# First K tiles on scaled tokens, with the shift's constant added as K leaves PSUM

**Profile.** How to read it: one execution, slowest core, us unless ns; L and a number is a source line. 1 busy time by engine, 2 the same in 40 slices (tenths; PEclk the granted TensorE clock), 3 DMA queues, 4 the chain that set the end, 5 groups by cost and what they waited for, 6 DMA issues and landing times.

```text
span 864.0 us, 12909 instructions; the slowest of 8 cores (851.3 to 864.0 us)
## 1 busy us (share of the span) xinstructions
PE 793.2 (92%) x4676; PEld 690.0 (80%) x4676; DVE 472.7 (55%) x611; ACT 302.7 (35%) x466; POOL 237.8 (28%) x162
## 2 busy tenths in 40 slices
PE   4869998999899997889999999999998989799996
PEld 2438997898798996889996786877876889699882
DVE  3875524893574655246446585575668543495002
ACT  4652311222541132433375175283483233210001
POOL 0033111311255222410246328228156245000000
PEclk9979999999999998999999999999999999999998
DMA  8992438247723547533331034151220435999930
GB/s 266 336 312 68 122 116 236 63 123 224 208 94 123 171 152 230 167 134 112 96 100 47 22 102 146 50 144 76 74 74 0 143 98 139 313 328 315 340 122 25
DMA packets 35162, 129.85 MB, mean 150 GB/s; under 512 B 3842, under 2 KB 5514, under 8 KB 33948
## 3 DMA queue, kind: packets, MB, share of 16 engines
q1 hardware_dynamic: 34524, 123.78, 46.0%
q10 hardware_dynamic: 576, 5.24, 1.9%
HBM read 116.95 MB, written 12.06 MB: 149 GB/s over the span
## 4 chain that ended last, share of the span: by engine, by line
PE 54%; DVE 18%; DMA 10%; ACT 5%; DVEq 5%; issue 5%; POOL 2%; ACTq 1%; POOLq 1%; SPq 0%
PE ps L773 8%; PE ps L775 8%; PE ps L774 8%; PE ps L1160 7%; PE ps L1075 6%; DMA ada<-in_ada_w 5%; PE ps L1082 3%; PE ps L1190 3%; DMA w_raw<-in_tiles 3%; PE ps L872 2%; DVE acc L1577 2%; DVE dn L1920 2%; PE ps L1173 2%; DVEq L1904 2%; DVE k_t L1671 1%
## 5 line engine op out<-in xcount | busy, mean ns | idle before, releaser
L462 POOL TENSOR_TENSOR w_lo<-w_raw,w_hi 128x1024 fp32r<-128x1024 f32 x66 | 169.0, 2568 | 426.3 <-ACT w_hi L1211 422.7
L1211 ACT ACTIVATE w_hi<-w_raw 128x1024 fp32r<-128x1024 f32 x74 | 76.4, 1054 | 66.5 <-DMA w_raw<-in_tiles 50.8
L773 PE MATMUL ps<-hw,w_hi 128*128 128x368 f32 (+1 forms) x256 | 89.9, 351 | 10.5 <-POOL w_lo L462 9.9
L773 PE MATMUL ps<-w_hi,h_hi 128*128 128x256 f32 (+1 forms) x320 | 91.6, 286 | 0.0
L775 PE MATMUL ps<-w_hi,h_lo 128*128 128x256 f32 (+1 forms) x320 | 91.1, 285 | 0.0
L774 PE MATMUL ps<-w_lo,h_hi 128*128 128x256 f32 (+1 forms) x320 | 91.0, 284 | 0.0
L774 PE MATMUL ps<-hw,w_hi 128*128 128x368 f32 (+1 forms) x256 | 86.9, 339 | 0.0
L775 PE MATMUL ps<-hw,w_lo 128*128 128x368 f32 (+1 forms) x256 | 86.7, 339 | 0.0
L1075 PE MATMUL ps<-p_buf,v_tok 128*128 128x368 f32 (+7 forms) x320 | 75.9, 383 | 9.4 <-DVEq L1968 9.3
L1075 PEld LDWEIGHTS ps<-p_buf,v_tok 128*128 128x128 f32 x320 | 54.6, 194 | 34.0 <-issue 15.6
L1577 DVE SCALAR_TENSOR_TENSOR acc<-ada,c_silu,acc 128x1024 f32<-128x1024 f32 x28 | 44.4, 1585 | 36.4 <-DMA ada<-in_ada_w 33.8
(11 more groups left out here) (254 smaller groups left out, 1585.9 us busy)
## 6 DMA issues: line engine op xcount, KB each, us to landing
w_raw<-in_tiles SPq DMA_DIRECT2D x74, 512.0 KB, 3.6
w_two<-in_tiles SPq DMA_DIRECT2D x28, 1024.0 KB, 11.1
ada<-in_ada_w SPq DMA_DIRECT2D x32, 512.0 KB, 4.2
ada_buf<-in_ada_w SPq DMA_DIRECT2D x16, 512.0 KB, 18.7
x_raw<-in_x_tok SPq DMA_DIRECT2D x8, 512.0 KB, 12.2
st_scratch<-st SPq DMA_DIRECT2D x16, 192.0 KB, 7.8
v_raw<-st_scratch SPq DMA_DIRECT2D x6, 512.0 KB, 6.4
xh_scratch<-xh_t SPq DMA_DIRECT2D x6, 512.0 KB, 4.3
```

Of the source, the lines that this page charges most:

```text
L462: return eng.tensor_tensor(w_lo[s][:], w_raw[s][:], w_hi[s][:].bitcast(F32), ALU.subtract)
L773: pe.matmul(dst, ah, bh, start=start, stop=False)
L1211: act.activation(w_hi[SLOT[n]][:], w_raw[SLOT[n]][:], ACT.Copy).then_inc(w_high, 1)
```

**Old kernel.**

| what | value |
|---|---|
| time, median of 3 runs (lowest to highest) | 865.45 us (862.39 to 871.22) |
| the profiled execution's own time | 865.55 us |
| its span on the slowest core (all cores) | 864.0 us (851.3 to 864.0) |
| TensorE matmul busy | 793.2 us, 92% |
| VectorE, ScalarE, GpSimd busy | 55%, 35%, 28% |
| TensorE busy from 0 to 40, 40 to 50, 50 to 61 us | 24.93, 9.83, 2.97 us |
| TensorE busy from 61 to 92, 92 to 150 us | 30.76, 56.24 us |
| granted clock in 40 to 50, 50 to 61, 61 to 92, 92 to 150 us | 1.00, 0.78, 0.91, 1.00 |
| DMA share in the same four | 1.00, 0.93, 0.28, 0.59 |
| high part of a weight tile, ScalarE, mean | 1054 ns |
| low part of a weight tile, GpSimd, mean | 2568 ns |
| weight tile of 512 KB, median from issue to landing | 3.6 us |

**Task.**

```python
mod_x = jax.nn.silu(c) @ ada_w[l] + ada_b[l]
shift_x, scale_x, gate_x = jnp.split(mod_x[:, None, :], 3, axis=-1)
hx = _rmsnorm(x, norm_g[l]) * (1 + scale_x) + shift_x
...                                   # hc: the same for the 256 context tokens, from c_ctx
p = h @ win                           # h: (tokens, 1024); q, k, v, o, z_a, u_b, z_b and gates
qk = jax.nn.silu(_short_conv(p[..., :2 * D_A], conv_qk))
```

**Change tried.** Only the scale's eight blocks of ada_w come before the first keys. `first_keys` runs on h without the shift; the shift's eight blocks and the turning of their rows stand between its steps over the channel blocks. The shift times the two K tiles is computed by matmuls of two columns (latent, context) into an unused half of a PSUM pair, and is added as a bias when ScalarE copies K from PSUM. h_hi and h_lo are written a second time, with the shift, for everything that follows. The token buffers x_raw, hx and eight of the ada buffers lie elsewhere in SBUF, and the order of the loads and spills is another.

```diff
             pe.wait_ge(pad_set, 1)
-            for n in range(2 * KB):
+            for n in range(KB):
                 ada_block(n)
-                if n == KB:
-                    turn_rows(0)
-            turn_rows(1)
+            turn_rows(0)
             RT.all_read(pe)
...
             def first_keys():
...
                             ins = pe.matmul(dst[2 * i + j][:, half, 0:b - a], w_hi[s[i]][:, c], h_lo[:, k, a:b], start=False,
                                             stop=(k == KB - 1))
...
+                    if k < KB - 1:
+                        ins.then_inc(first_used, 1)
+                    if k < 4:
+                        ada_block(KB + 2 * k)
+                        ada_block(KB + 2 * k + 1)
+                    if k == 4:
+                        turn_rows(1)
+                    if k == KB - 2:
+                        pe.wait_ge(ht_done, 1)
+                        for i in range(2):
+                            for n in range(KB):
+                                c = slice(n * P, (n + 1) * P)
+                                three(bias_at[:, 2 * i:2 * i + 2], w_hi[s[i]][:, c], w_lo[s[i]][:, c], sh_hi[:, n, :], sh_lo[:, n, :],
+                                      n == 0, n == KB - 1)
...
             def first_values(n):
+                if n == 0:
+                    pe.wait_ge(h_low, 2 * KB)
...
             mod_rows(0)
+            highs_to(1)
+            for k in range(KB):
+                act.wait_ge(hx_scaled, k + 1)
+                act.activation(h_hi[:, k, :], hx[:, k, :], ACT.Copy).then_inc(h_high, 1)
             mod_rows(1)
-            highs_to(1)
             act.wait_ge(ht_done, 1)
             for k in range(KB):
+                if k < KB - 1:
+                    act.wait_ge(first_used, k + 1)
+                else:
+                    RA.wait(act, ("kx", 2 * FIRST + 1))
                 for c, row in ((slice(TC, TA), SHIFT0), (slice(0, TC), SHIFT0C)):
                     ins = act.activation(h_hi[:, k, c], hx[:, k, c], ACT.Identity, bias=mod[:, row, k:k + 1])
                 ins.then_inc(h_high, 1)
-            highs_to(3)
+                if k >= KB - 3:
+                    highs_to(min(k - 3, 3))
...
             def key(ki):
...
+                if ki == 0:
+                    pair = RA.wait(act, ("kc", (2 * FIRST, 2 * FIRST + 1)[BIAS_IN // 2]))
+                    act.activation(k_bias[:], pair[:, 1, 0:4].rearrange("p (i s) -> p i s", s=2), ACT.Copy)
+                    act.drain()
...
-                act.activation(cb[:, 1:T + 1], flat(pair), ACT.Copy).then_inc(RA.out(("kx", m)), 1)
+                act.activation(cb[:, 1:T + 1], flat(pair), func, bias=bias[0]).then_inc(RA.out(("kx", m)), 1)
...
+            scaled(0)
+            scaled(1)
             for k in range(KB):
-                for c, n, _ in parts:
-                    dve.tensor_scalar(hx[:, k, c], hx[:, k, c], gain[:, n, k:k + 1], None, ALU.mult)
+                dve.wait_ge(h_high, k + 1)
+                dve.tensor_tensor(h_lo[:, k, :], hx[:, k, :], h_hi[:, k, :].bitcast(F32), ALU.subtract).then_inc(h_low, 1)
+                if k + 2 < KB:
+                    scaled(k + 2)
             dve.wait_ge(row_done, 2)
...                                    # modulation, sh_hi and sh_lo of 8 columns each
             dve.drain().then_inc(ht_done, 1)
             for k in range(KB):
-                dve.wait_ge(h_high, k + 1)
+                dve.wait_ge(h_high, KB + k + 1)
...
```

The load queue (SyncE):

```diff
-            for n in range(2 * KB - 1):
+            for n in range(KB):
                 load_ada(n)
-            sp.wait_ge(ada_used, 2)
-            load_to(0)
-            load_ada(2 * KB - 1)
-            sp.wait_ge(ada_used, 4)
-            load_to(1)
-            for i in range(NCX):
-                spill(i)
             sp.dma_start(tab2[:], tab2_in).then_inc(c_tab2, 16)
-            for i in range(2, RING):
+            for i in range(2):
                 sp.wait_ge(ada_used, 2 * i + 2)
                 load_to(i)
+            for n in range(KB, KB + 4):
+                sp.wait_ge(ada_used, n - 3)
+                load_ada(n)
+            for i in range(3):
+                spill(i)
+            for n in range(KB + 4, 2 * KB):
+                sp.wait_ge(ada_used, n - 3)
+                load_ada(n)
+            for i in range(2, RING):
+                sp.wait_ge(ada_used, KB + 2 * i + 2)
+                load_to(i)
+            for i in range(3, NCX):
+                spill(i)
```

More of the change, by code:

```diff
@@ L191, in program @@
         eps = const("eps", [P, 1])
+        sh_hi = const("sh_hi", [P, KB, 2], F32R)
+        sh_lo = const("sh_lo", [P, KB, 2], F32R)
+        k_bias = const("k_bias", [P, 2, 2])
         zero = const("zero", [P, 1])
@@ L221, in program @@
         HA_END = const.at
-        hx = at("hx", [P, KB, TA], F32, HA + size([P, KB, TA]))
         HEAD_KV = size([P, 2, TA]) + size([P, NCH, DH])
@@ L238, in program @@
         v_tok = [v_all[h % 2] for h in range(HEADS)]
-        r = Region(KVB, W1)
+        hx = at("hx", [P, KB, TA], F32, KVB)
+        assert KVB + size([P, KB, TA]) <= W1
+        r = Region(HA, HA + size([P, KB, TA]))
         x_raw = [r(f"x_raw{i}", [P, D]) for i in range(NCH)]
@@ L252, in program @@
         rows_sb = [r(f"rows_sb{i}", [P, 512]) for i in range(2)]
-        ada_at = [RING_AT + i * BLOCK for i in range(KB)] + [HA + i * BLOCK for i in range(KB)]
+        ada_at = [RING_AT + i * BLOCK for i in range(KB)] + [RING_AT + (4 + i % 4) * BLOCK for i in range(KB)]
         ada_buf = [at(f"ada_buf{i}", [P, D], F32, to) for i, to in enumerate(ada_at)]
@@ L359, in program @@
         RT = Ring("start", sem, [p[:] for p in ps[0:3]], jobs_s)
-        jobs_a = [("kx", 2 * FIRST), ("kc", 2 * FIRST), ("kx", 2 * FIRST + 1), ("kc", 2 * FIRST + 1)]
+        jobs_a = [("kc", 2 * FIRST), ("kx", 2 * FIRST), ("kc", 2 * FIRST + 1), ("kx", 2 * FIRST + 1)]
         for n in range(len(VG_FROM)):
@@ L385, in program @@
         RA = Ring("pair", sem, [ps[(i - len(jobs_a)) % 4][:] for i in range(4)], jobs_a)
+        ROWS_IN = (3 + len(jobs_a)) % 4
+        assert ROWS_IN in (0, 2)
+        BIAS_IN = 2 - ROWS_IN
         jobs_p = []
@@ L431, in wait_used @@
             elif n == "k":
-                RA.wait(eng, ("kc", t[1]))
+                RA.wait(eng, ("kx" if t[1] // 2 == FIRST else "kc", t[1]))
             elif n == "vg":
@@ L476, in program @@
         ht_done, h_high, h_low = sem("ht_done"), sem("h_high"), sem("h_low")
+        hx_scaled, first_used = sem("hx_scaled"), sem("first_used")
         k_conv, k_silu = sem("k_conv"), sem("k_silu")
@@ L861, in first_keys @@
             def first_keys():
-                dst = [RA.take(pe, (n, m)) for m in (2 * FIRST, 2 * FIRST + 1) for n in ("kx", "kc")]
+                dst = [RA.take(pe, (n, m)) for m in (2 * FIRST, 2 * FIRST + 1) for n in ("kc", "kx")]
+                bias_at = dst[BIAS_IN][:, 1, 0:4]
                 s = [weights(("k", 2 * FIRST + i)) for i in range(2)]
-                rows = ((0, 0, TC, TC + 512), (0, 1, TC + 512, TA), (1, 0, 0, TC))
+                rows = ((0, 0, 0, TC), (1, 0, TC, TC + 512), (1, 1, TC + 512, TA))
                 for k in range(KB):
@@ L878, in first_keys @@
                                             stop=(k == KB - 1))
-                            if k == KB - 1 and (j, half) != (0, 0):
+                            if k == KB - 1 and (j, half) != (1, 0):
                                 ins.then_inc(RA.done, 1)
+                    if k < KB - 1:
[12 more added lines that the diff above has]
+                                      n == 0, n == KB - 1)
             def second_step(g):
@@ L1257, in key @@
                     act.wait_ge(k_conv, ki)
+                if ki == 0:
+                    pair = RA.wait(act, ("kc", (2 * FIRST, 2 * FIRST + 1)[BIAS_IN // 2]))
+                    act.activation(k_bias[:], pair[:, 1, 0:4].rearrange("p (i s) -> p i s", s=2), ACT.Copy)
+                    act.drain()
+                bias = [k_bias[:, ki, s_:s_ + 1] if ki < 2 else 0.0 for s_ in range(2)]
+                func = ACT.Identity if ki < 2 else ACT.Copy
                 pair = RA.wait(act, ("kx", m))
-                act.activation(cb[:, 1:T + 1], flat(pair), ACT.Copy).then_inc(RA.out(("kx", m)), 1)
+                act.activation(cb[:, 1:T + 1], flat(pair), func, bias=bias[0]).then_inc(RA.out(("kx", m)), 1)
                 pair = RA.wait(act, ("kc", m))
-                act.activation(cbc[:, 1:TC + 1], pair[:, 0, 0:TC], ACT.Copy).then_inc(RA.out(("kc", m)), 1)
+                act.activation(cbc[:, 1:TC + 1], pair[:, 0, 0:TC], func, bias=bias[1]).then_inc(RA.out(("kc", m)), 1)
             def key_silu(ki):
@@ L1637, in _, with scaled @@
             parts = ((slice(TC, TA), 0, SHIFT0), (slice(0, TC), 1, SHIFT0C))
+            def scaled(k):
+                for c, n, _ in parts:
+                    ins = dve.tensor_scalar(hx[:, k, c], hx[:, k, c], gain[:, n, k:k + 1], None, ALU.mult)
```

(17 more changed lines are left out.)

**Forecast.** TensorE was taken as the bound, nearly gapless from 61.17 us: -7 us at the keys' start, +11.9 us put into the stage, +2 us at its end, +7 us at first values; partly absorbed, +5.5 us, 871.0 us, range 864 to 877 us.

**After the run.** The kernel now needs 1.3% more time.

| | before | changed |
|---|---|---|
| median of 4 runs (lowest to highest) | 868.34 us (862.39 to 889.88) | 878.46 us (874.73 to 879.53) |
| ratio, 95% interval | 1 | 1.013 (1.007 to 1.019) |
| spans of the eight cores, profiled execution | 851.3 to 864.0 us | 866.1 to 877.8 us |
| TensorE matmul busy | 793.2 us | 805.4 us |

The medians are of all runs. In some executions the cores of a die ran at a lower granted clock and took some per cent longer; the ratios, and the column of the median core further down, leave such runs out, so that the ratio is not the quotient of the two medians, and the kernel with the bias matmuls spread, where two of four runs were such and the others took 877.21 and 874.11 us, has none. The change made the kernel 1.3% slower, some 11 us.

A forecast was written before the change was run, and what follows sets the result against it.

The forecast's parts named there:

- The keys start 7 us earlier: Head before the first key matmuls: high part near 46.5 us, GpSimd's low parts 7.5 us, keys near 54 us.
- Modulation blocks and turning of rows put into the key stage: Key stage on TensorE: eight modulation blocks add 4.2 us, the second turning of rows adds 1.9 us.
- The bias, 48 x 0.12 = 5.8 us: Key stage on TensorE: 48 two-column matmuls at 0.12 us each, the turning's rate, add 5.8 us.
- The end of the stage, +2 us: Before the second step: ScalarE makes the last shifted h block and copies the bias before K, about 2 us more.
- VectorE writes all of h_lo twice, which can hold back the values a little: Before the first values: VectorE's second writing of h_lo may delay them a little; no separate size given.
- A part may be absorbed: Stages after the first values: some wait for DMA, so +7 us there may shrink to +5.5 us in all.
- The other side: Strongest opposite case: emptier DMA queue, GpSimd at 2.57 us, keys near 50.5 us, small matmuls hidden in gaps; about 861 us.

**Why the prediction was wrong in size.**

The prediction had the right sign and too small a size: +5.5 us, to 871.0 us with 864 to 877 us as its range, against a measured 878.5 us and a ratio of 1.013 (1.007 to 1.019), 11 us. At the first values (the first matmuls for V) it had +7 us, and the profiled executions show +14.2 us.

The main cause: the first values start 14.2 us later than before (108.5 against 94.3 us, median of the cores), and two things hold them back side by side, the run of 48 two-column bias matmuls, which also takes TensorE's clock to half, and the second writing of all of h on ScalarE and VectorE. Without the bias run alone they start at 103.6 us, without the second writing alone at 105.0 us, and without both at 94.9 us, with a ratio of 1.0045 (1.0011 to 1.0078).

Step by step:

- **The keys start 7 us earlier: right in size, by luck.** It was 6.5 us by the median of the cores. The prediction let GpSimd's low parts of two weight tiles set the start. They took 2.4 us each, not 3.75 us, and were ready at 52.2 us; the start waited for the first block of h until 53.7 us, behind a VectorE that worked beside GpSimd (scaling four slices of h took 4.0 us, where 16 had taken 7.5 us in the kernel before).
- **Modulation blocks and turning of rows put into the key stage, 4.2 + 1.9 us: right.** They took four times 0.99 us and 1.68 us; the twelve key matmuls behind each pair of blocks take 2.54 us in place of 2.35 us. In sum 6.4 us.
- **The bias, 48 x 0.12 = 5.8 us: this step failed.** The spacing of 0.11 us holds only for the first part of the run. Then the granted clock falls to half, with TensorE busy throughout, and the spacing becomes 0.21 us: 7.6 us for the run, and the last key block takes 6.0 us in place of 3.5 us. That is 10.1 us, 4.3 us above the forecast. With 256 columns in each of the 48 matmuls the clock stayed at 1.00 until behind the last key block, the run took 5.8 us and the keys ended 3.4 us earlier. Put alone into the kernel before, such a run delays the values by 7.8 us, and the ratio is 1.0093 (1.0068 to 1.0119).
- **The end of the stage, +2 us: this step failed too, at 4.5 us.** ScalarE's detour over the last shifted block of h and the bias made TensorE's wait in front of the second step 2.9 us longer (3.7 against 0.8 us). On the slowest core the granted clock came back to 2.4 GHz at 100.6 us and in that wait, at 104.0 us, fell to 1.2 GHz again, and the second step took 1.6 us more (3.4 against 1.8 us between its start and the first values). This second fall is not the bias run's: with 256 columns in each bias matmul the clock was full up to the wait, and the second step took 3.3 us all the same. Without the second writing of h the wait was 1.4 us and the step 1.8 us, with the bias run kept.
- **"VectorE writes all of h_lo twice, which can hold back the values a little": named, and not priced as a limit of its own.** In the changed kernel VectorE was done at 104.9 us, 0.2 us before the second step, so it adds nothing to the sum there. With the bias matmuls gone the keys end at 92.4 us, near the 91.8 us of the kernel before, and the values still start at 103.6 us, since ScalarE and VectorE are at the second writing. So a smaller bias price would not have saved the change.
- **"A part may be absorbed", 1.5 of 7 us: not in the profiled executions.** The delay is 14.9 us at the next second step and 15 us at TensorE's last matmul. From 150 us on before, and from 165 us on after, TensorE is busy 668 us in both. In the timed runs the median core lost 13.8 us and the slowest 13 us against twelve later runs of the kernel before, and the slowest 11 us against the three measured with the change.
- **The other side, 861 us with keys from 50.5 us and the small matmuls hidden in gaps:** GpSimd was as fast as it asks, and the start waited for h instead; there were no gaps to hide in either, TensorE is busy in all of 62 to 100 us. The 50.5 us also don't follow from the prediction's own figures: 46.5 us and twice 2.57 us are 51.6 us.

In sum, by the medians of the cores: -6.5 us at the start, +16.2 us in the key stage (47.1 against 30.9 us), +2.9 us in the wait, +1.6 us in the second step, together +14.2 us.

At full clock the 48 matmuls came every 0.11 us with two moving columns and every 0.12 us with 256: the moving side hardly counted. On the page TensorE: Matmul & The Clock Gate, section LDWEIGHTS (loading the stationary operand), the Trainium skill says that loading the stationary operand takes its columns divided by 1.2 in nanoseconds; for 128 columns that gives an estimate of 107 ns. Both spacings at full clock agree with it. At half clock the spacing was 0.21 us, about twice the estimate, and the measurement decides.

Open: how much of what is left without both (1.0045) comes from the later loads and spills, and how much from the moved buffers, was not tried. Nor was VectorE's slowness beside GpSimd isolated.

**What to carry to other kernels.**

Bringing the start of a stage forward pays only what remains after the work put into the stage, and here that work was priced at a clock which it took away itself: price a run of tiny matmuls together with the wide ones right behind it, or deal the tiny ones out among wide ones (here the same work then ended 4.2 us earlier). Price a longer wait of TensorE with the clock behind it as well: here 2.9 us more of waiting cost 1.6 us more in the step that followed. And where a change writes an operand twice, work out when the second copy is complete as a limit of its own, next to TensorE's sum. Two limits side by side show in experiments as two removals that bring little alone (4.9 and 3.5 us) and much together (13.6 us).

**What the hardware showed that was not expected.**

- The clock fell under a busy TensorE. In 88 to 95 us of the changed kernel it was busy for 7.00 of 7.00 us with two-column matmuls and the granted clock of the stretch was 0.67, falling from 2.4 to 1.2 GHz. In the kernel before with such a run alone it fell as well (0.66 in 96 to 101 us), with the other engines idle. With 256-column matmuls in the same place it was 1.00.
- The clock also fell in waits: in the wait of 3.7 us of the changed kernel (0.50 from 104.0 us on) and in that of 6.1 us without the bias run (0.50 in the stretch behind it), not in the wait of 1.4 us without both (1.00). The Trainium skill, on the page TensorE: Matmul & The Clock Gate, section Why this matters for your kernels, asks for no long idle gaps between bursts of matmuls. These three waits agree with that. In the busy run there was no gap, and the clock fell all the same; there the measurement decides.
- VectorE was slow beside GpSimd. Its last two pieces of h_lo took 1.7 us in the changed kernel, from 103.21 us, with GpSimd idle, and 3.7 us in the kernel without the bias run, from 99.11 us, with GpSimd busy for 4.32 of the 5.00 us from 97 to 102 us. By the Trainium skill, page SBUF — State Buffer, section SBUF: two separate sides, a VectorE instruction with two tensors from SBUF and a GpSimd instruction that reads SBUF shut each other out for their whole length. These rows agree; no run here took GpSimd's work away to see VectorE's alone.

The first of the two in the timeline of its kernel, the second in the chain of waits of its own:

```profile
103.21 1.68 DVE L1708 SCALAR_TENSOR_TENSOR h_lo<-hx,mod,h_hi 128x1024 fp32r<-128x1024 f32 x2 [4.20 <-ACT h_hi L1283]
```

```profile
99.11 3.70 DVE h_lo L1703 x2
```
